# Output product of the eight sample rows in fp32 with four column groups, fourth in its stage

## The chip, the cores and the metric

The kernel runs on one core of a Trainium2 chip. The metric is the device time of one execution in microseconds (us); lower is better. The engines spoken of are TensorE (PE, with its weight loads shown as PEld), VectorE (DVE), ScalarE (ACT), GpSimd (POOL) and SyncE (SP), which issues most DMAs.

## The reference, cut to what matters

One step of a decoder layer for a prompt of 1024 rows and a sample group of 8 rows, all of width 1024. The change touches the last product of the mixer and the first layer norm:

```
def merge(x, branches, w_gate_l, b_gate_l, w_branch_l, w_out_l):
    gates = jax.nn.sigmoid((x @ w_gate_l).reshape(*lead, N_BRANCH, D_MODEL) + b_gate_l)
    br = jnp.einsum('...nw,nwd->...nd', o, w_branch_l)
    return (gates * br).sum(-2) @ w_out_l          # w_out_l is 1024 x 1024, fp32

x <- LN(ALPHA * x + merge(...))                    # then the router and 16 experts, top 2
```

## The kernel before

All 1032 rows (1024 prompt, 8 sample) are kept transposed in on-chip memory. The merge stage (`merge_weight` on DVE, the loop over 32 weights on PE) makes the merged activations `mT`, feature-major: eight chunks of 128 features by 1032 rows. The stage that follows, the output stage, multiplies `mT` by `w_out`, tile by tile of 128 rows, and it is here that the change sits.

fp32 accuracy comes from a split. Each operand is written as high plus low part in fp32r, and a product takes three fp32r matmuls (`mm3`, lines 556 to 558 of the profile): high by high, high by low, low by high. For the activations the high part goes to a ring of three tiles, `mring`, and the low part `mL` is written over `mT` in place. For the weights there are `wo_hi` and `wo_lo`, one pair for each half of 512 output columns; the second half is loaded only when the merge stage is over.

`y_half(s, n)` on PE makes half n of tile s: 8 chunks of 3 matmuls, 24 in all, each streaming 512 columns, whatever the number of rows. Tiles are taken in the order of `WORDER`: position s = 0 is the sample tile with its 8 rows, s = 1 to 8 are the prompt tiles with 128 rows. The result of tile s lies in the PSUM banks `(s % 2) * 2 + n`. PE's order is written out by hand: halves (0,0), (1,0), (0,1), (1,1), and then for each s from 2 to 8: `y_half(s, 0)`, the logits of tile s-2, `y_half(s, 1)`, `x1_transposes(s - 1)`. For s = 2 the transposes of tile 0, `x1_transposes(0)`, stand between the two halves.

DVE runs `normed(s)`: it waits for semaphore `y1` (one count for each finished tile), adds the residual `xin`, takes the statistics (`bn_stats`, `bn_aggr`), and scales (ACT does the square root in between). Its last instruction raises `x1`; `x1_transposes(s)` on PE waits for `x1` to be s + 1. `merged_high` (ACT) and `merged_low` (DVE) split the tiles ahead; the tile that is wanted first is split on DVE alone by `first_tile`, seven chunks before the last merge weight and one after. The norms, logits and routing of all tiles end in the scatter of rows to the experts, and the expert stage follows.

Of the kernel before, what the change touches and what calls it, by code (L numbers as in the profile page):

```python
# [12 lines left out]
F32 = mybir.dt.float32  # L13
# [5 lines left out]
ALU = mybir.AluOpType  # L19
# [3 lines left out]
P = 128  # L23
D = 1024
KD = D // P
SEQ = 1024
NT = SEQ // P
NB = 8
TOK = SEQ + NB
# [5 lines left out]
W = 256  # L35
# [3 lines left out]
ALPHA = 2.0 ** 0.25  # L39
# [34 lines left out]
def build(nc, a):  # L74

    ctx = ExitStack()
    with ctx:
# [3 lines left out]
        def at(off, shape, dt=F32):  # L81
# [5 lines left out]
        GOES_ON = {  # L87
            "hid": ("sc", 64), "h": ("sc_free", 64), "hs": ("ex", 64), "htr": ("pv", 16), "hT": ("evicted", 45),
            "xtr": ("proj", 45), "xh": ("pt0", 64), "xl": ("ks", 16), "w13h": ("kq", 8), "w13l": ("dv", 24),
            "w2h": ("sgd", 96), "w2l": ("wsplit", 64), "hl": ("mlo", 10), "dna": ("tb_mm", 2), "down": ("tb_src", 2), "ya": ("obT", 9), "yb": ("dT", 9),   # L90
            "fdma": ("lfg", 128), "selfd": ("lfg", 160), "kc": ("lfg", 192), "sinit": ("idx", 1), "self": ("wsp_m", 4), "selfs": ("tbl", 48),
            "vdma2": ("kdma0", 128), "vdma3": ("kdma1", 128), "vc0": ("lfg", 704), "vc1": ("vc1", 0),
            "plg": ("po_mm", 6), "lgT": ("oDn", 6), "sel16": ("fb", 1),
# [4 lines left out]
        def S(name):  # L98
            name = GOES_ON.get(name, (name, 0))[0]
            if name not in sems:  # L100
                sems[name] = ctx.enter_context(nc.semaphore(name))
            return sems[name]
# [15 lines left out]
        mT = at(MT, [P, KD, TOK])  # L118
# [102 lines left out]
        dT = at(RING, [P, 2, TOK])  # L221
# [3 lines left out]
        ps = ctx.enter_context(nc.psum_tensor("ps", [P, 8, 512], F32))  # L225
# [65 lines left out]
        WORDER = RORDER  # L291
# [4 lines left out]
        wo_lo = [at(OT + OB, [P, KD, 512], F32R), at(XT, [P, KD, 512], F32R)]  # L296
        wo_hi = [at(QK, [P, KD, 512], F32R), at(XT + 16384, [P, KD, 512], F32R)]
        mL = at(MT, [P, KD, TOK], F32R)
        mring = at(QK + 16384, [P, 3, KD, P], F32R)
# [10 lines left out]
        xin = at(OT + 3 * OB, [P, 2, D])  # L310
# [99 lines left out]
        def emit_sp2(sp):  # L410
# [22 lines left out]
            def load_x(s):  # L433
                t = WORDER[s]
                r = rows(t)
                sp.dma_start(xin[0:r, s % 2, :], a["x"][t * P:t * P + r, :]).then_inc(S(f"xin{s % 2}"), 16)

            load_x(0)
            load_x(1)
# [95 lines left out]
            for s in range(NT + 1):  # L535
                t = WORDER[s]
                r = rows(t)
                sp.dma_start(acc[0:r, s, 0:D], a["yd"][t * P:t * P + r, :]).then_inc(S(f"yg{s}"), 16)
            for s in range(NT + 1):
                t = WORDER[s]  # L540
# [11 lines left out]
        def emit_pe2(pe, mm, tr):  # L552

            def mm3(out, hi, lo, mhi, mlo, start, stop):

                mm(out, hi, mhi, start=start, stop=False)  # L556
                mm(out, hi, mlo, start=False, stop=False)  # L557
                return mm(out, lo, mhi, start=False, stop=stop)  # L558
# [72 lines left out]
            for j in range(4 * KD):  # L631
                n, ch, u = j // KD, j % KD, j % 2
                branch, slot = MERGED[n], OUT_SLOT[MERGED[n]]
                pe.wait_ge(S("wsplit"), 2 * j + 2)
                hi, lo = wH[u], wL[:, u, :]
                for c in range(3):
                    q = 3 * j + c
                    s = ((u + c) % 2) * 2
                    tk = slice(c * CH, (c + 1) * CH)
                    pe.wait_ge(S("mp"), q + 1)  # L640
                    for k in range(KD):
                        w = slice(k * P, (k + 1) * P)
                        m = mm3(ps[:, s, 0:CH], hi[:, w], lo[:, w], xH[:, k, tk], xL[:, k, tk], k == 0, k == KD - 1)
# [9 lines left out]
            def y_half(s, n):  # L653
                t = WORDER[s]
                r = rows(t)
                if s >= 2:
                    pe.wait_ge(S("z"), s - 1)
                pe.wait_ge(S("mlo"), s + 2 if s else 1)
                if s == 0 and n == 0:
                    pe.wait_ge(S("sgd"), 95)  # L660
                if n == 0:
                    pe.wait_ge(S("wo0s"), 8)
                for k in range(KD):
                    if s == 0 and n == 0 and k == KD - 1:
                        pe.wait_ge(S("mlo"), 2)
                    if n == 1 and s == 0:
                        pe.wait_ge(S("wo1s"), k + 1)
                    if s == NT and n == 1 and k == 5:
                        positions(1)
                    m = mm3(ps[0:r, (s % 2) * 2 + n, :], mring[:, s % 3, k, 0:r], mL[:, k, t * P:t * P + r],  # L670
                            wo_hi[n][:, k, :], wo_lo[n][:, k, :], k == 0, k == KD - 1)
                if n == 1:
                    m.then_inc(S("y1"), 1)

            def batch_of(s):
                return sum(s >= b1 for _, b1 in BATCHES)
# [38 lines left out]
                mm(ps[:, 6 + b % 2, 144:144 + w], rt["before"][:], m_, start=True, stop=True)  # L715
                mm(ps[:, 6 + b % 2, 256:256 + w], rt["ones2"][:], m_, start=True, stop=True).then_inc(S("pos"), 1)

            y_half(0, 0)
            y_half(1, 0)
            y_half(0, 1)  # L720
            y_half(1, 1)
            for s in range(2, NT + 1):
                y_half(s, 0)
                if s == 2:
                    x1_transposes(0)
                else:
                    if s == 3:
                        logits(0)
                    part_logits(s - 2)
                if s == 7:  # L730
                    pe.wait_ge(S("rc"), 112)
                    positions(0)
                y_half(s, 1)
                if s == 2:
                    part_logits(0)
                else:
                    logits(s - 2)
                x1_transposes(s - 1)
# [67 lines left out]
        def emit_act2(act):  # L806
# [32 lines left out]
            def merged_high(s):  # L839
                t = WORDER[s]  # L840
                r = rows(t)
                if s >= 3:
                    act.wait_ge(S("y1"), s - 2)
                act.copy(mring[:, s % 3, :, 0:r], mT[:, :, t * P:t * P + r]).then_inc(S("mhi"), 1)

            act.wait_ge(S("merged"), 1)
            merged_high(1)
            for k in range(KD):
                act.wait_ge(S(f"wo1_{k // 4}"), 16)
                act.copy(wo_hi[1][:, k, :], wo_raw[1][:, k, :]).then_inc(S("wo1h"), 1)  # L850
            merged_high(2)

            def evict_x1T(s):
                r = rows(WORDER[s])
# [25 lines left out]
            for s in range(NT + 1):  # L880
                if s == 2:
                    evict_x1T(0)
                if s >= 2:
                    evict_logits(s - 2)
                    evict_x1T(s - 1)
                act.wait_ge(S("var"), s + 2)
                act.activation(rv[:, 1:2], rv[:, 0:1], ACT.Sqrt).then_inc(S("sd"), 1)
                if s + 3 <= NT:
                    merged_high(s + 3)
                if s == 5:  # L890
                    scores(0)
                if s == 7:
                    scores(1)
# [104 lines left out]
        def emit_dve2(dve, link, out_high, last_item):  # L998
# [151 lines left out]
                    split_out_weights(j - 3 * KD)  # L1150

            def first_tile(chunks):
                t = WORDER[0]
                r = rows(t)
                hi, m = mring[:, 0, chunks, 0:r], mT[:, chunks, t * P:t * P + r]
                link(dve.tensor_copy(hi, m))
                dve.tensor_tensor(mL[:, chunks, t * P:t * P + r], m, hi.bitcast(F32), ALU.subtract).then_inc(S("mlo"), 1)

# [8 lines left out]
            def merged_low(s):  # L1167
                t = WORDER[s]
                r = rows(t)
                dve.wait_ge(S("mhi"), s)  # L1170
                m = mT[:, :, t * P:t * P + r]
                dve.tensor_tensor(mL[:, :, t * P:t * P + r], m, mring[:, s % 3, :, 0:r].bitcast(F32), ALU.subtract).then_inc(S("mlo"), 1)

            merged_low(1)
            dve.memset(rt["ones2"][:], 1.0)
            dve.memset(cmp[:], 0.0)
            dve.memset(rv[:], 1.0)
# [7 lines left out]
            for k in range(KD):  # L1185
                dve.wait_ge(S("wo1h"), k + 1)
                dve.tensor_tensor(wo_lo[1][:, k, :], wo_raw[1][:, k, :], wo_hi[1][:, k, :].bitcast(F32), ALU.subtract
                                  ).then_inc(S("wo1s"), 1)
            merged_low(2)

            R = rt

            def normed(s):
                r = rows(WORDER[s])
                dve.wait_ge(S(f"xin{s % 2}"), 16 * (s // 2 + 1))
                dve.wait_ge(S("y1"), s + 1)
                z = acc[0:r, s, 0:D]
                for n in range(2):
                    m = dve.scalar_tensor_tensor(z[:, n * 512:(n + 1) * 512], xin[0:r, s % 2, n * 512:(n + 1) * 512], ALPHA,
                                                 ps[0:r, (s % 2) * 2 + n, :], ALU.mult, ALU.add)  # L1200
                link(m)
                dve.sem_inc(S("z"), 1)
                for c in range(2):
                    m = dve.bn_stats(st12[0:r, c, :], z[:, c * 512:(c + 1) * 512])
                link(m)
                link(dve.bn_aggr(mv2[0:r, :], st12[0:r].rearrange("p c s -> p (c s)")))
                dve.tensor_scalar(rv[0:r, 0:1], mv2[0:r, 1:2], EPS, None, ALU.add).then_inc(S("var"), 1)
                dve.wait_ge(S("wo"), 48)
                link(dve.scalar_tensor_tensor(z, z, mv2[0:r, 0:1], ln1[0][0:r, :], ALU.subtract, ALU.mult))
                dve.wait_ge(S("sd"), s + 2)  # L1210
                link(dve.reciprocal(rv[0:r, 0:1], rv[0:r, 1:2]))
                dve.scalar_tensor_tensor(z, z, rv[0:r, 0:1], ln1[1][0:r, :], ALU.mult, ALU.add).then_inc(S("x1"), 1)
# [118 lines left out]

            for s in range(NT + 1):
                normed(s)
                if s + 3 <= NT:
                    merged_low(s + 3)
                if s == 5:
                    choose(0)
                if s == 6:
                    place(0)
                if s == 7:  # L1340
                    choose(1)
                    place(1)
# [1183 lines left out]
```

## Time and profile before

| | us |
|---|---|
| median of 3 runs | 1388.04 (1387.4 to 1389.52) |
| the profiled execution | 1387.05 |
| its span in the trace | 1385.1 |
| PE busy | 1284.9 (93%) |
| output stage, PE's first to last half | 887.2 to 1000.2 |

Times inside the trace count from the start of the span. 1.95 us of the profiled execution lie outside the span. A matmul's row shows its start and its duration; since matmuls are pipelined, the distance from one start to the next is what a matmul costs, and the duration holds a tail of some 0.2 us beside it. A matmul with plain fp32 operands appears as two records.

### The profile page before, as it was taken

Reading aid. Unit: us, or ns where it says so; the run is one execution under the profiler, and the core shown is the slowest. Engines: PE = TensorE matmul, PEld = TensorE weight load, DVE = VectorE, ACT = ScalarE, POOL = GpSimd, SP = SyncE. Lnnn points to the kernel's source line nnn. Section 1 sums busy time; section 2 is a strip of 40 time slices with the busy share of each in tenths; the row PEclk is TensorE's granted clock in tenths of the full one; section 3 lists DMA queues with packets and bytes.
Section 4 is the critical chain, followed back from the end, with each engine's and each line's share of the span. In section 5 each row is a group of like instructions: output and inputs, shape, how many; then the busy total and the mean of one; then the engine's idle time right before and its main releaser. Section 6 shows DMA issues by size and latency. Waiting matters only on the chain.

```text
span 1385.1 us, 20400 instructions
## 1 busy us (share of the span) xinstructions
PE 1284.9 (93%) x7866; PEld 1088.2 (79%) x7866; DVE 880.8 (64%) x1441; ACT 577.3 (42%) x895; POOL 233.1 (17%) x213
## 2 busy tenths in 40 slices
PE   6999999998999999999999999999939999999970
PEld 4788657784589999999888999877738778888850
DVE  3574454434657767766333444566789899999967
ACT  3453564324631111111111111212237788988867
POOL 0200000007022322321111000000357212121230
PEclk9999999999999999999999999999959999999995
DMA  8123301002056665555564423312499996778986
GB/s 245 34 106 115 132 1 37 24 1 92 1 164 187 212 197 188 179 183 180 174 235 162 164 71 121 137 63 92 152 348 367 361 282 227 265 269 282 411 232 244
DMA packets 75428, 240.24 MB, mean 173 GB/s; under 512 B 17093, under 2 KB 27556, under 8 KB 61502
## 3 DMA queue, kind: packets, MB, share of 16 engines
q1 hardware_dynamic: 48598, 160.80, 32.4%
q0 software_dynamic: 18032, 61.31, 14.9%
q10 hardware_dynamic: 8704, 16.84, 3.4%
q8 instruction: 63, 1.03, 0.3%
q14 instruction: 31, 0.25, 0.1%
HBM read 215.65 MB, written 65.76 MB: 203 GB/s over the span
## 4 chain that ended last, share of the span: by engine, by line
PE 79%; DVE 5%; ACT 4%; DMA 3%; issue 2%; SPq 0%; DVEq 0%; POOLq 0%; ACTq 0%
PE ps L556 19%; PE ps L558 18%; PE ps L557 18%; PE ps L1576 5%; PE ps L1600 3%; PE ps L1601 3%; PE ps L1602 3%; PE ps L1707 3%; PE ps L1747 2%; DMA b<-in_w 2%; PE ps L598 1%; DVE b L1346 1%; ACT b L994 1%; ACT b L990 1%; ACT b L906 1%
## 5 line engine op out<-in xcount | busy, mean ns | idle before, releaser
L556 PE MATMUL ps<-b,b 128*128 128x344 f32 (+2 forms) x1488 | 524.5, 353 | 4.0 <-DVE b L1387 1.9
L558 PE MATMUL ps<-b,b 128*128 128x344 f32 (+2 forms) x1488 | 514.5, 346 | 0.0
L557 PE MATMUL ps<-b,b 128*128 128x344 f32 (+2 forms) x1488 | 514.3, 346 | 0.0
L556 PEld LDWEIGHTS ps<-b,b 128*128 128x128 f32 (+1 forms) x1488 | 278.5, 187 | 38.0 <-issue 12.1
L558 PEld LDWEIGHTS ps<-b,b 128*128 128x128 f32 (+1 forms) x1488 | 278.2, 187 | 24.3
L557 PEld LDWEIGHTS ps<-b,b 128*128 128x128 f32 (+1 forms) x1488 | 278.5, 187 | 20.9
L836 ACT ACTIVATE b<-ps,b 128x344 f32<-128x344 f32 x96 | 52.6, 548 | 391.7 <-PE ps L558 391.6
L1346 DVE TENSOR_TENSOR b<-b,b 128x2048 fp32r<-128x2048 f32 x64 | 146.6, 2292 | 17.6 <-ACT b L906 14.0
L1132 DVE TENSOR_TENSOR b<-b,ps 128x344 f32<-128x344 f32 x72 | 36.8, 512 | 176.3 <-PE ps L558 169.8
L1576 PE MATMUL ps<-b,b 128*128 128x128 f32 (+1 forms) x782 | 115.5, 280 | 26.6 <-DMA b<-tmp_xs 12.2
L1576 PEld LDWEIGHTS ps<-b,b 128*128 128x128 f32 (+1 forms) x782 | 91.3, 143 | 51.6 <-DMA b<-tmp_xs 12.3
L906 ACT CAST b<-b 128x2048 fp32r<-128x2048 f32 x64 | 123.5, 1932 | 8.8 <-DMA b<-in_w 5.8
L1600 PE MATMUL ps<-b,b 128*128 128x512 f32 (+1 forms) x320 | 122.8, 384 | 2.6 <-DVE b L2036 2.4
L1601 PE MATMUL ps<-b,b 128*128 128x512 f32 (+1 forms) x320 | 120.2, 376 | 0.0
L1602 PE MATMUL ps<-b,b 128*128 128x512 f32 (+1 forms) x320 | 119.5, 373 | 0.0
L1450 POOL DMA_INDIRECT tmp_yd<-b,b x32 | 65.3, 2041 | 218.0 <-ACT b L940 100.6
L1434 POOL DMA_INDIRECT tmp_xs<-b,b x36 | 49.7, 1380 | 272.8 <-issue 255.5
L2028 DVE TENSOR_TENSOR b<-b,b 128x1024 fp32r<-128x1024 f32 x40 | 48.9, 1223 | 67.8 <-ACT b L1880 66.6
L1382 DVE TENSOR_TENSOR b<-b,b 128x2048 fp32r<-128x2048 f32 x32 | 73.1, 2284 | 1.4 <-ACT b L948 1.4
L2184 DVE CUSTOM_DVE_ANT_0 b<-ps,b 128x128 f32<-128x128 f32 (+7 forms) x64 | 45.9, 755 | 42.4 <-PE ps L1707 21.4
L1600 PEld LDWEIGHTS ps<-b,b 128*128 128x128 f32 x320 | 60.8, 190 | 15.2 <-issue 4.1
L1880 ACT CAST b<-b 128x1024 fp32r<-128x1024 f32 x40 | 42.0, 1049 | 67.4 <-PE ps L1602 55.8
(289 smaller groups left out, 1506.3 us busy)
## 6 DMA issues: line engine op xcount, KB each, us to landing
b<-in_w SPq DMA_DIRECT2D x96, 1024.0 KB
b<-in_w_merge SPq DMA_DIRECT2D x32, 640.5 KB, 4.0
tmp_xs<-b ACTq DMA_DIRECT2D x32, 514.0 KB
b<-tmp_xs SPq DMA_DIRECT2D x32, 514.0 KB
b<-in_w_in SPq DMA_DIRECT2D x8, 1024.0 KB, 7.4
b<-in_xT SPq DMA_DIRECT2D x4, 1024.0 KB, 11.9
b<-in_w_out SPq DMA_DIRECT2D x4, 1024.0 KB, 8.1
b<-in_x SPq DMA_DIRECT2D x8, 512.0 KB, 4.1
```

Of the source, the lines that this page charges most:

```text
L556: mm(out, hi, mhi, start=start, stop=False)
L557: mm(out, hi, mlo, start=False, stop=False)
L558: return mm(out, lo, mhi, start=False, stop=stop)
L836: act.activation(sg[:, q % 2, :], ps[:, (q % 2) * 2, 0:CH], ACT.Sigmoid, bias=bias).then_inc(S("sgd"), 1)
L906: act.copy(w13_hi[w13_slot(m)][:].rearrange("p k n -> p (k n)"), w13_raw[m % 4][:].rearrange("p k n -> p (k n)")).then_inc(S("w13h"), 1)
L1346: dve.tensor_tensor(lo, raw, hi.bitcast(F32), ALU.subtract).then_inc(S("w13l"), 1)
L1382: dve.tensor_tensor(lo, raw, hi.bitcast(F32), ALU.subtract).then_inc(S("w2l"), 1)
L1450: pool.indirect_dma_start(a["yd"], bass.IndirectOffsetOnAxis(rt["to"][:, q % 8:q % 8 + 1], 0), yo[q % 4][:], None, bounds_check=TOK - 1, o ...
L1576: return nc.tensor.transpose(out, in_, ident[0:n, 0:n])
L1600: mm(ps[:, j % 2, 0:cw], hi, whi, start=(k == 0), stop=False)
L1601: mm(ps[:, j % 2, 0:cw], hi, wlo, start=False, stop=False)
L1602: m = mm(ps[:, j % 2, 0:cw], lo, whi, start=False, stop=(k == KD - 1))
```

## The change

The sample tile no longer goes through `mm3`. A new function `y_sample` makes its whole 1024 output columns in plain fp32: the stationary operand is `mT` itself, 128 features by 8 rows, and the moving operands are `wo_hi` and then `wo_lo`, 256 columns each, read as fp32. The array's columns are used in four groups of 32: group g holds the output columns 256 g to 256 g + 255 at PSUM partitions 32 g to 32 g + 7 of bank 4. That is 8 chunks x 2 parts x 4 groups = 64 matmuls.

It is placed fourth: (1,0), (2,0), (1,1), `y_sample`, then the loop over s, which skips `y_half(2, 0)` as already made. The prompt tiles' banks become `((s + 1) % 2) * 2 + n`. `y1` counts tile 1 first and then the sample, so `normed(0)`, which is still the first on DVE, waits for `y1` of 2. It now adds the residual in four instructions of 8 x 256 instead of two of 8 x 512, and `load_x` of the sample tile becomes four DMAs, one for each group. `first_tile` now splits tile 1 (128 rows) instead of the sample tile (8 rows), and `merged_low(3)` and `merged_high(3)` are made ahead of the loop instead of inside its first round.

```diff
-                sp.dma_start(xin[0:r, s % 2, :], a["x"][t * P:t * P + r, :]).then_inc(S(f"xin{s % 2}"), 16)
+                if r < P:
+                    for g in range(4):
+                        sp.dma_start(xin[32 * g:32 * g + r, s % 2, 0:W], a["x"][t * P:t * P + r, g * W:(g + 1) * W]).then_inc(S(f"xin{s % 2}"), 16)
...
             def y_half(s, n):
...
-                if s >= 2:
+                if s >= 3:
                     pe.wait_ge(S("z"), s - 1)
-                pe.wait_ge(S("mlo"), s + 2 if s else 1)
-                if s == 0 and n == 0:
+                pe.wait_ge(S("mlo"), s + 1 if s >= 2 else 1)
+                if s == 1 and n == 0:
                     pe.wait_ge(S("sgd"), 95)
...
-                    m = mm3(ps[0:r, (s % 2) * 2 + n, :], mring[:, s % 3, k, 0:r], mL[:, k, t * P:t * P + r],
+                    m = mm3(ps[0:r, ((s + 1) % 2) * 2 + n, :], mring[:, s % 3, k, 0:r], mL[:, k, t * P:t * P + r],
                             wo_hi[n][:, k, :], wo_lo[n][:, k, :], k == 0, k == KD - 1)
...
+            def y_sample():
+                pe.wait_ge(S("wo1s"), KD)
+                for k in range(KD):
+                    for i, w_ in enumerate((wo_hi, wo_lo)):
+                        for g in range(4):
+                            m = mm(ps[32 * g:32 * g + NB, 4, 0:W], mT[:, k, SEQ:TOK], w_[g // 2][:, k, g % 2 * W:g % 2 * W + W].bitcast(F32),
+                                   start=(k == 0 and i == 0), stop=(k == KD - 1 and i == 1))
+                m.then_inc(S("y1"), 1)
...
-            y_half(0, 0)
             y_half(1, 0)
-            y_half(0, 1)
+            y_half(2, 0)
             y_half(1, 1)
+            y_sample()
             for s in range(2, NT + 1):
-                y_half(s, 0)
+                if s > 2:
+                    y_half(s, 0)
                 if s == 2:
                     x1_transposes(0)
...
             def first_tile(chunks):
-                t = WORDER[0]
+                t = WORDER[1]
...
             def normed(s):
-                dve.wait_ge(S(f"xin{s % 2}"), 16 * (s // 2 + 1))
-                dve.wait_ge(S("y1"), s + 1)
+                dve.wait_ge(S(f"xin{s % 2}"), 16 * (s // 2 + 1) + (48 if s % 2 == 0 else 0))
+                dve.wait_ge(S("y1"), max(2, s + 1))
...
+                if r < P:
+                    for g in range(4):
+                        m = dve.scalar_tensor_tensor(z[:, g * W:(g + 1) * W], xin[32 * g:32 * g + r, 0, 0:W], ALPHA,
+                                                     ps[32 * g:32 * g + r, 4, 0:W], ALU.mult, ALU.add)
```

PE's instructions around `x1_transposes(0)` before the change: the last two matmuls of `y_half(2, 0)`, the eight transposes of the sample tile (the wait `x1` is for `normed(0)`), and the first of `y_half(2, 1)`.

```order
L557 MATMUL ps<-b_41280_168,b_156672_173 128x512
L558 MATMUL ps<-b_140288_170,b_66048_172 128x512
L1576 MATMUL ps<-b_196624_65,b_99072_179 128x8 [waits wo,x1]
L1576 MATMUL ps<-b_196624_65,b_99072_179 128x8 x7
L556 MATMUL ps<-b_16384_171,b_156672_173 128x512 [waits mlo,z]
```

The same place after the change (`b_66048_51` is `mT`, `b_140288_170` and `b_16384_171` are `wo_hi`, `b_41280_168` and `b_0_169` are `wo_lo`).

```order
L684 MATMUL ps<-b_41280_168,b_66048_51 8x256 x2
L684 MATMUL ps<-b_0_169,b_66048_51 8x256 x2
L1595 MATMUL ps<-b_196624_65,b_99072_179 128x8 [waits wo,x1]
L1595 MATMUL ps<-b_196624_65,b_99072_179 128x8 x7
L560 MATMUL ps<-b_16384_171,b_156672_173 128x512 [waits mlo]
```

The transposes of the sample tile, which had halves (1,0), (1,1) and (2,0) between them and the end of the sample's product or inside it, now follow directly behind that product.

DVE's instructions at the start of `normed(0)` before the change: the split of the second half of the weights, `merged_low(2)`, and the residual of the sample tile.

```order
L1187 TENSOR_TENSOR b_0_169<-b_0_167,b_16384_171 128x512 [waits wo1h] x7
L1172 TENSOR_TENSOR b_66048_172<-b_66048_51,b_156672_173 128x8x128 [waits mhi]
L1199 SCALAR_TENSOR_TENSOR b_99072_179<-b_57792_180,ps 8x512 [waits y1,xin0]
L1199 SCALAR_TENSOR_TENSOR b_99072_179<-b_57792_180,ps 8x512
L1204 BN_STATS b_138208_256<-b_99072_179 8x6 [waits dve_chain]
```

The same place after the change; the split ahead of it is now that of tile 3.

```order
L1201 TENSOR_TENSOR b_0_169<-b_0_167,b_16384_171 128x512 [waits wo1h] x7
L1186 TENSOR_TENSOR b_66048_172<-b_66048_51,b_156672_173 128x8x128 [waits mhi]
L1214 SCALAR_TENSOR_TENSOR b_99072_179<-b_57792_180,ps 8x256 [waits y1,xin0]
L1214 SCALAR_TENSOR_TENSOR b_99072_179<-b_57792_180,ps 8x256 x3
L1223 BN_STATS b_138208_256<-b_99072_179 8x6 [waits dve_chain]
```

The order of DVE's steps stays; two instructions became four, and the count of `y1` that the first of them waits for rose from 1 to 2.

## Rows read from the trace of the kernel before

**Rows 1.** The page, part 1: busy time, share of the span, instructions.

```profile
PE 1284.9 (93%) x7866; PEld 1088.2 (79%) x7866; DVE 880.8 (64%) x1441; ACT 577.3 (42%) x895; POOL 233.1 (17%) x213
```

**Rows 2.** Stretches: length, busy us of PE, PEld, DVE, ACT, POOL, granted clock, DMA.

```profile
887.20:915.00 27.80, 27.80 (x123) 17.66 (x120) 20.16 (x39) 9.70 (x15) 0.00 (x0) 1.00 0.52 191
1000.20:1018.00 17.80, 7.44 (x63) 5.91 (x61) 14.87 (x83) 12.45 (x14) 7.43 (x7) 0.66 0.94 363
```

**Rows 3.** Timeline of PE: start, duration, first matmul of each part of the output stage.

```profile
887.22 0.40 PE L556 MATMUL ps<-b,b 128*8 128x512 f32 x1
...
892.77 0.39 PE L556 MATMUL ps<-b,b 128*128 128x512 f32 x1
...
898.31 0.39 PE L556 MATMUL ps<-b,b 128*8 128x512 f32 x1
...
903.80 0.39 PE L556 MATMUL ps<-b,b 128*128 128x512 f32 x1
...
915.00 0.66 PE L1576 MATMUL ps<-b,b 8*128 8x8 f32 x8
```

**Rows 4.** Timeline of PE: plain fp32 matmuls in four column groups.

```profile
63.96 1.09 PE L1592 MATMUL ps<-b,b 128*8 128x65 f32 x64
...
73.76 0.28 PE L1602 MATMUL ps<-b,b 128*128 128x260 f32 x1
74.18 1.93 PE L1592 MATMUL ps<-b,b 128*8 128x128 f32 x64
...
699.86 1.48 PE L598 MATMUL ps<-b,b 128*32 128x256 f32 x18
...
719.12 1.07 PE L598 MATMUL ps<-b,b 128*32 128x256 f32 x16
```

**Rows 5.** Timeline of DVE, `normed(0)`; and by form, 128 x 256 out of PSUM.

```profile
904.08 1.27 DVE L1199 SCALAR_TENSOR_TENSOR b<-b,ps 8x512 f32<-8x512 f32 x2 [2.77 <-PE ps L558]
...
908.59 1.27 DVE L1212 SCALAR_TENSOR_TENSOR b<-b,b,b 8x1024 f32<-8x1024 f32 x1
```

```profile
L2126 DVE TENSOR_SCALAR b<-ps 128x256 f32<-128x256 f32 x16 | 6.8, 424 | 41.4 <-PE ps L1576 41.1
```

**Rows 6.** Timeline of DVE and of PE: the last tile's norm and transposes.

```profile
1005.33 1.28 DVE L1212 SCALAR_TENSOR_TENSOR b<-b,b,b 128x1024 f32<-128x1024 f32 x1
```

```profile
1006.67 1.97 PE L1576 MATMUL ps<-b,b 128*128 128x128 f32 x8 [1.93 <-DVE b L1212]
```

**Rows 7.** Timeline of PE: full and half speed.

```profile
10.73 3.60 PE L1592 MATMUL ps<-b,b 128*8 128x128 f32 x64 [10.73 <-DMA b<-in_w_in]
16.77 0.77 PE L1600 MATMUL ps<-b,b 128*128 128x512 f32 x1 [2.44 <-DVE b L2036]
...
22.46 0.53 PE L1601 MATMUL ps<-b,b 128*128 128x512 f32 x1
22.83 0.39 PE L1602 MATMUL ps<-b,b 128*128 128x512 f32 x1
...
1000.23 1.07 PE L1576 MATMUL ps<-b,b 128*128 128x128 f32 x8
```

**Rows 8.** Timeline of DVE around `first_tile`; and by form, the widest split.

```profile
876.72 0.18 DVE L1156 CAST b<-b 128x56 fp32r<-128x56 f32 x1
...
878.09 0.51 DVE L1132 TENSOR_TENSOR b<-b,ps 128x344 f32<-128x344 f32 x1 [0.93 <-PE ps L558]
...
882.82 0.51 DVE L1132 TENSOR_TENSOR b<-b,ps 128x344 f32<-128x344 f32 x1 [3.67 <-PE ps L558]
```

```profile
L1007 DVE TENSOR_TENSOR b<-b,b 128x1280 fp32r<-128x1280 f32 x32 | 47.8, 1493 | 1.1
```

**Rows 9.** Timeline of DVE and of SP: splits and loads ahead of the stage.

```profile
889.85 1.23 DVE L1172 TENSOR_TENSOR b<-b,b 128x1024 fp32r<-128x1024 f32 x1 [0.65 <-ACT b L844]
...
897.57 2.50 DVE L1187 TENSOR_TENSOR b<-b,b 128x512 fp32r<-128x512 f32 x4 [1.36 <-ACT b L850]
```

```profile
864.42 0.71 SPq L436 DMA_DIRECT2D b<-in_x  x2
```

More of the change, by code:

```diff
@@ L89, in build @@
             "xtr": ("proj", 45), "xh": ("pt0", 64), "xl": ("ks", 16), "w13h": ("kq", 8), "w13l": ("dv", 24),
-            "w2h": ("sgd", 96), "w2l": ("wsplit", 64), "hl": ("mlo", 10), "dna": ("tb_mm", 2), "down": ("tb_src", 2), "ya": ("obT", 9), "yb": ("dT", 9),
+            "w2h": ("sgd", 96), "w2l": ("wsplit", 64), "hl": ("mlo", 9), "dna": ("tb_mm", 2), "down": ("tb_src", 2), "ya": ("obT", 9), "yb": ("dT", 9),
             "fdma": ("lfg", 128), "selfd": ("lfg", 160), "kc": ("lfg", 192), "sinit": ("idx", 1), "self": ("wsp_m", 4), "selfs": ("tbl", 48),
@@ L435, in load_x @@
                 r = rows(t)
-                sp.dma_start(xin[0:r, s % 2, :], a["x"][t * P:t * P + r, :]).then_inc(S(f"xin{s % 2}"), 16)
+                if r < P:
+                    for g in range(4):
+                        sp.dma_start(xin[32 * g:32 * g + r, s % 2, 0:W], a["x"][t * P:t * P + r, g * W:(g + 1) * W]).then_inc(S(f"xin{s % 2}"), 16)
+                else:
+                    sp.dma_start(xin[:, s % 2, :], a["x"][t * P:t * P + r, :]).then_inc(S(f"xin{s % 2}"), 16)
             load_x(0)
@@ L663, in y_half @@
                 for k in range(KD):
-                    if s == 0 and n == 0 and k == KD - 1:
+                    if s == 1 and n == 0 and k == KD - 1:
                         pe.wait_ge(S("mlo"), 2)
-                    if n == 1 and s == 0:
+                    if n == 1 and s == 1:
                         pe.wait_ge(S("wo1s"), k + 1)
@@ L841, in merged_high @@
                 r = rows(t)
-                if s >= 3:
+                if s >= 4:
                     act.wait_ge(S("y1"), s - 2)
@@ L846, in emit_act2 @@
             act.wait_ge(S("merged"), 1)
-            merged_high(1)
+            merged_high(2)
             for k in range(KD):
@@ L850, in emit_act2 @@
                 act.copy(wo_hi[1][:, k, :], wo_raw[1][:, k, :]).then_inc(S("wo1h"), 1)
-            merged_high(2)
+            merged_high(3)
             def evict_x1T(s):
@@ L887, in emit_act2 @@
                 act.activation(rv[:, 1:2], rv[:, 0:1], ACT.Sqrt).then_inc(S("sd"), 1)
-                if s + 3 <= NT:
+                if s and s + 3 <= NT:
                     merged_high(s + 3)
@@ L1152, in first_tile @@
             def first_tile(chunks):
-                t = WORDER[0]
+                t = WORDER[1]
                 r = rows(t)
-                hi, m = mring[:, 0, chunks, 0:r], mT[:, chunks, t * P:t * P + r]
+                hi, m = mring[:, 1, chunks, 0:r], mT[:, chunks, t * P:t * P + r]
                 link(dve.tensor_copy(hi, m))
@@ L1169, in merged_low @@
                 r = rows(t)
-                dve.wait_ge(S("mhi"), s)
+                dve.wait_ge(S("mhi"), s - 1)
                 m = mT[:, :, t * P:t * P + r]
                 dve.tensor_tensor(mL[:, :, t * P:t * P + r], m, mring[:, s % 3, :, 0:r].bitcast(F32), ALU.subtract).then_inc(S("mlo"), 1)
-            merged_low(1)
+            merged_low(2)
             dve.memset(rt["ones2"][:], 1.0)
@@ L1188, in emit_dve2 @@
                                   ).then_inc(S("wo1s"), 1)
-            merged_low(2)
+            merged_low(3)
             R = rt
@@ L1194, in normed @@
                 r = rows(WORDER[s])
-                dve.wait_ge(S(f"xin{s % 2}"), 16 * (s // 2 + 1))
-                dve.wait_ge(S("y1"), s + 1)
+                dve.wait_ge(S(f"xin{s % 2}"), 16 * (s // 2 + 1) + (48 if s % 2 == 0 else 0))
+                dve.wait_ge(S("y1"), max(2, s + 1))
                 z = acc[0:r, s, 0:D]
-                for n in range(2):
-                    m = dve.scalar_tensor_tensor(z[:, n * 512:(n + 1) * 512], xin[0:r, s % 2, n * 512:(n + 1) * 512], ALPHA,
-                                                 ps[0:r, (s % 2) * 2 + n, :], ALU.mult, ALU.add)
+                if r < P:
+                    for g in range(4):
+                        m = dve.scalar_tensor_tensor(z[:, g * W:(g + 1) * W], xin[32 * g:32 * g + r, 0, 0:W], ALPHA,
+                                                     ps[32 * g:32 * g + r, 4, 0:W], ALU.mult, ALU.add)
+                else:
+                    for n in range(2):
+                        m = dve.scalar_tensor_tensor(z[:, n * 512:(n + 1) * 512], xin[0:r, s % 2, n * 512:(n + 1) * 512], ALPHA,
+                                                     ps[0:r, ((s + 1) % 2) * 2 + n, :], ALU.mult, ALU.add)
                 link(m)
@@ L1333, in emit_dve2 @@
                 normed(s)
-                if s + 3 <= NT:
+                if s and s + 3 <= NT:
                     merged_low(s + 3)
```

## The prediction

> **What bounds the kernel now.** I read the page first: PE is busy 93% of the span [rows 1]. The change sits in one stage, so the next view is the table of stretches. From 887.2 to 915.0, PE is busy for all 27.80 us at a granted clock of 1.00 [rows 2]: here each us of PE's work, and each us that PE waits, moves the end. Then the timeline of PE says what these 27.8 us are made of [rows 3]. The sample's halves start at 887.22 and 898.31 and last 892.77 - 887.22 = 5.55 and 903.80 - 898.31 = 5.49 us, 11.04 together, for eight rows. What is left is three full halves, 27.78 - 11.04 = 16.74 us (5.58 each). The transposes of the sample tile start at 915.00 with no wait. The last view is DVE's chain between product and transposes: `normed(0)` starts at 904.08, right when half (0,1) ends, and its last instruction ends at 908.59 + 1.27 = 909.86 [rows 5]. So this chain has 5.1 us in hand before PE comes to the transposes. That margin is what the new order uses up.
>
> **The part that shrinks.** Before: 48 fp32r matmuls, 11.04 us. After: 64 plain fp32 matmuls of 256 columns, in 16 rounds of four groups. The trace has this form three times [rows 4]. 32 matmuls (8 rounds; 64 records, two each) took 1.09 us at 65 columns and 1.93 us at 128: 0.84 us for 63 more columns in 8 rounds, 1.67 ns per column and round, and a tail of 0.22 us. At 256 columns that is 0.427 us a round; the third round of L598 bears it out, 1.48 - 1.07 = 0.41. Sixteen rounds: 6.83 us, 7.05 with the tail. Bounds: 6.6 (16 x 0.41) and 1.93 x 4 = 7.7 (twice the columns, twice the rounds, the fixed part scaled too). The entry from full matmuls into groups cost 74.18 - 73.76 = 0.42 us in place of one step of 0.12; that is the upper end, nothing is the lower; I take 0.1, since the sample's projection at 74.18 had just changed weights and banks as well. Taken alone, this edit is worth 11.04 - 6.93 = 4.1 us.
>
> The Trainium skill ("TensorEngine Tiling (Array Packing)", Key Properties) says that a switch of tiling mode drains TensorE. With the 0.3 us of the row above for that drain the sum below would be 0.2 us larger. The trace agrees that there is something to pay, and it is small.
>
> **The wait that comes in.** `x1_transposes(0)` now stands directly behind `y_sample` and waits for all of `normed(0)`, which cannot begin before the sample's last matmul. From the point where PE could have gone on to DVE's start it is 0.28 us, tail and signal (903.80 to 904.08) [rows 3, 5]; then the chain, 909.86 - 904.08 = 5.78 us; plus what four residual instructions cost over two. One of 128 x 256 out of PSUM takes 424 ns [rows 5], and two neighbours overlap by some 0.06 us, so four are 1.5 us instead of 1.27: +0.23 us. At the last tile PE starts 0.06 us after the norm's last instruction (1005.33 + 1.28 to 1006.67) [rows 6]. Together 0.28 + 6.01 + 0.06 = 6.35 us, 6.1 of them behind the last matmul's end. Nothing else is in PE's queue: half (2,0), which used to cover this chain, has been made earlier. Behind the wait lie the transposes, half (2,1) and the whole rest of the stage.
>
> The sum to the transposes: 16.74 (three full halves, (1,0), (2,0), (1,1)) + 0.1 + 6.83 + 6.35 = 30.02 us, against 27.78. **The transposes come 2.2 us later**: 4.1 saved, 6.35 waited.
>
> **The clock behind the wait.** PE has then stood still for 6.1 us. At the end of the stage the same eight transposes took 1.07 us at 1000.23 and 1.97 us at 1006.67 [rows 6, 7], behind a last wait of 1.93 us in a stretch in which PE works 7.44 of 17.80 us; the granted clock of that stretch is 0.66 on the mean [rows 2], so it fell there from 2.4 to 1.2 GHz. An unbroken 6.1 us is a longer standstill than that last wait. So I expect half speed at the restart. How long it lasts, the start of the program shows: work resumed at 16.77 and went in steps of 0.43 us until 22.46, 13 steps, and then at full speed, some 5.9 us later [rows 7]. The same here: the transposes (0.6 us) lose 0.4, which leaves 4.8 us, or 11 matmuls at 0.43 where 5.55 / 24 = 0.231 is normal: 11 x 0.20 = 2.2. **Together 2.6 us.** Bounds: nothing if the clock holds, and 4.2 us if slow time is counted from the first work at 10.73 (9.4 us of work up to 22.6; 19 matmuls x 0.20 + 0.4, rounded).
>
> The Trainium skill ("TensorE: Matmul & The Clock Gate", Why this matters for your kernels) warns that an idle gap in mid-kernel brings the clock back to its lower level. It speaks against this change. By a rule without it the sum would end at +2.2, with it at +4.8; the row at 1006.67 agrees with it.
>
> **What costs nothing.** `first_tile` takes 128 columns a chunk instead of 8. Two instructions of 896 columns, at the 1.49 us of a 1280-column split, are at most 2.1 us from 876.72, so DVE's next product moves from 878.09 by at most 0.8 us; PE is two products ahead of it, and the one after waits 3.67 us for PE [rows 8]. The second part, one chunk, ends before 889.85, and half (1,0) wants it only for its last chunk at about 892. `merged_low(2)` ends at 891.1, before half (2,0) at 892.8, and the last weight split ends at 900.1, before the last chunk of half (1,1) at 903 and `y_sample` at 904 [rows 9]. The four small DMAs of `load_x` start at 864.42 in place of one, 23 us before the stage. On SP they push only the next `load_x`; the weight loads at 887 wait for the merge anyway. The loads of later `xin` move with `z`, and tile 2 needs its own 10 us later. `normed(1)` now follows `normed(0)` at once and ends near 923, PE wants it near 926 or, with the clock held, 923.8: covered, by under 1 us in the second case. From half (3,0) on the rhythm is the old one, so the delay goes whole to the end.
>
> **Sum.** +2.2 + 2.6 = +4.8 us. The profiled execution, 1387.05 (1385.1 in the span, 1.95 around it), would be 1391.9. It lies 1.0 below the median of the runs; the forecast is the median plus the difference, **1392.8 us**.
>
> **Rivals.** (a) *The clock holds* over the wait: +2.2, 1390.2. For it: the earlier fall came in a stretch of thin work, not after one gap. Against: in that stretch there was at least some work. 12%. (b) *The groups do not run side by side* at 256 columns with weights from two buffers: 64 x 0.427 = 27 us, +20, about 1413. The three rows speak against it. 3%. (c) *Faster: the wait is covered.* If DVE's chain were not what PE waits for, only the 4.1 us of saved work would count: 1384. It decides at a chain of 4.1 us from last matmul to transposes: below that the saving wins. The rows give 6.35, the chain alone 6.01, so it would need the order on PE to be other than printed. 5%. (d) *The delay is given back*: between 1000 and 1018 the DMA engines are 94% busy [rows 2]; if the scatters' and weights' traffic bound that stretch and did not shift, part of the 4.8 would vanish and the time would be near 1390. Nearly all of it is set off by this stage's own steps, so it shifts. 5%. The forecast keeps 75%.
>
> **Range and chances.** 0.2% is 2.8 us, about what a measurement of this kernel can tell from no change. The low end is (a) on the profiled time, 1387.05 + 2.2 = 1389.3. The high end is 1388.04 + 2.2 + 4.2 + 1.1 (product 0.87, entry 0.2) = 1395.5. Slower by more than 0.2% holds when the clock falls: 0.71 of the forecast's 0.75, all of (b), 0.04 of (a) and (d): 0.78. Within: 0.17. Faster: 0.05.
>
> **What would show it.** In the profile after: L684 with 128 records from about 904 to 911; a wait of PE of some 6 us before the 8 x 8 transposes, released by the last DVE instruction of the norm; these transposes near 917.2; matmuls at 0.43 us steps behind them for 4 to 6 us; everything from `y_half(3,0)` on 4.8 us later. It would be wrong if PE has no gap there, if the steps behind the gap are 0.24 at once, or if L684's rounds are far from 0.43 us.

## The result and the profile after

| | before | after |
|---|---|---|
| median | 1388.04 us (1387.15 to 1389.52, 5 runs) | 1394.57 us (1393.14 to 1396.28, 5 runs) |
| span of the profiled execution | 1385.1 us | 1392.4 us |
| ratio, 95% interval | | 1.0039 [1.0027, 1.0051] |

The change makes the kernel slower, by 0.27% to 0.51%, which is 3.8 to 7.1 us, 5.4 in the middle. The medians differ by 6.5 us; the same kernel in a second group of runs gave 1.0040 [1.0027, 1.0053] with medians 4.7 us apart. So 5.4 is the number to explain.

The table of stretches of the changed kernel first: to the sample tile's transposes, from there to the end of the output stage, and the stretch behind it. Columns as in [rows 2]; the granted clock is the third number from the end.

```profile
886.80:917.10 30.30, 23.91 (x202) 16.79 (x200) 15.80 (x34) 7.85 (x12) 0.00 (x0) 0.93 0.44 157
917.10:1005.10 88.00, 87.98 (x503) 70.50 (x504) 57.88 (x161) 18.39 (x32) 8.64 (x8) 0.96 0.31 103
1005.10:1023.10 18.00, 7.76 (x62) 6.12 (x61) 15.08 (x84) 12.45 (x14) 7.69 (x7) 0.60 0.95 365
```

Where PE was busy for all of 27.80 us before [rows 2], it is now idle for 6.4 of 30.3. The timeline of PE shows it, with the first half at the top.

```profile
886.84 0.40 PE L560 MATMUL ps<-b,b 128*128 128x512 f32 x1
...
903.61 7.09 PE L684 MATMUL ps<-b,b 128*8 128x256 f32 x128
917.12 1.02 PE L1595 MATMUL ps<-b,b 8*128 8x8 f32 x8 [6.41 <-DVE b L1231]
918.07 0.80 PE L560 MATMUL ps<-b,b 128*128 128x512 f32 x1
918.66 0.63 PE L561 MATMUL ps<-b,b 128*128 128x512 f32 x1
...
922.50 0.63 PE L561 MATMUL ps<-b,b 128*128 128x512 f32 x1
922.93 0.56 PE L562 MATMUL ps<-b,b 128*128 128x512 f32 x1
923.32 0.39 PE L560 MATMUL ps<-b,b 128*128 128x512 f32 x1
...
927.29 0.48 PE L560 MATMUL ps<-b,b 128*128 128x512 f32 x1
...
1035.41 1.97 PE L1595 MATMUL ps<-b,b 128*128 128x128 f32 x8 [12.38 <-DMA b<-tmp_xs]
```

The sample product is one row of 7.09 us where two halves took 11.04 [rows 3]. Behind it PE waits 6.41 us, released by the last instruction of the norm (L1231, which was L1212). Then the matmuls go in steps of 0.43 us up to 922.93 and in steps of 0.23 from 923.32. The granted clock of the slow stretch is 0.50, that is 1.2 instead of 2.4 GHz:

```profile
917.20:923.20 6.00, 6.00 (x20) 4.91 (x21) 5.72 (x10) 1.25 (x3) 0.00 (x0) 0.50 0.28 93
```

The wait is the whole of DVE's chain, as its timeline shows:

```profile
910.85 1.70 DVE L1214 SCALAR_TENSOR_TENSOR b<-b,ps 8x256 f32<-8x256 f32 x4 [9.91 <-PE ps L684]
912.70 1.28 DVE L1223 BATCH_NORM_STATS2 b<-b 8x6 f32<-8x512 f32 x2
...
914.31 1.26 DVE L1228 SCALAR_TENSOR_TENSOR b<-b,b,b 8x1024 f32<-8x1024 f32 x1
...
915.79 1.27 DVE L1231 SCALAR_TENSOR_TENSOR b<-b,b,b 8x1024 f32<-8x1024 f32 x1
```

Since the first half begins at another time in each profile (885.80 to 888.82 over all of them, 887.22 to 888.56 for the kernel before alone), the stages are best compared by their own length, from the first half's first matmul. Half (3,0) began at 922.45 before, read from the same view:

```profile
922.45 0.48 PE L556 MATMUL ps<-b,b 128*128 128x512 f32 x1
```

| us | before | after |
|---|---|---|
| first half to the sample's transposes | 915.00 - 887.22 = 27.78 | 917.12 - 886.84 = 30.28 |
| from there to half (3,0) | 922.45 - 915.00 = 7.45 | 927.29 - 917.12 = 10.17 |
| from there to the first expert transposes | 1030.35 - 922.45 = 107.90 | 1035.41 - 927.29 = 108.12 |
| sum | 143.13 | 148.57 |
| from there to the end of the span | 354.75 | 356.99 |

The stage, from the first half to the first expert transposes, is 5.4 us longer: 2.5 from saving and wait, 2.7 from the slow steps, 0.2 elsewhere. The start of the expert stage at 1030.35 was seen in this row of the timeline before, and the second profile of the changed kernel has it at 1035.41 too, 148.35 behind its first half.

```profile
1030.35 1.97 PE L1576 MATMUL ps<-b,b 128*128 128x128 f32 x8 [12.16 <-DMA b<-tmp_xs]
```

### The profile page after: what moved, and what is told of

The parts are those of the page before. It is cut to its first block, busy times and chain, and to the rows that moved or that the text cites. A ratio compares the mean times of both kernels' runs of the same rounds, so it can differ in the third digit from the quotient of the medians.

```text
span 1392.4 us, 20561 instructions
## 1 busy us (share of the span) xinstructions
PE 1286.1 (92%) x7946; PEld 1090.9 (78%) x7946; DVE 881.9 (63%) x1442; ACT 576.5 (41%) x894; POOL 233.4 (17%) x213
## 3 DMA queue, kind: packets, MB, share of 16 engines
q8 instruction: 63, 1.03, 0.3%
## 4 chain that ended last, share of the span: by engine, by line
PE 79%; DVE 5%; ACT 4%; DMA 3%; issue 2%; POOL 0%; SPq 0%; POOLq 0%; DVEq 0%; ACTq 0%
PE ps L560 18%; PE ps L562 18%; PE ps L561 18%; PE ps L1595 5%; PE ps L1619 3%; PE ps L1620 3%; PE ps L1621 3%; PE ps L1726 3%; PE ps L1766 2%; DMA b<-in_w 2%; PE ps L602 1%; ACT b L1008 1%; ACT b L1004 1%; ACT b L920 1%; PE ps L1758 1%
## 5 line engine op out<-in xcount | busy, mean ns | idle before, releaser
L560 PE MATMUL ps<-b,b 128*128 128x344 f32 (+1 forms) x1472 | 520.3, 353 | 4.1 <-issue 2.1
L562 PE MATMUL ps<-b,b 128*128 128x344 f32 (+1 forms) x1472 | 509.8, 346 | 0.0
L561 PE MATMUL ps<-b,b 128*128 128x344 f32 (+1 forms) x1472 | 509.7, 346 | 0.0
L560 PEld LDWEIGHTS ps<-b,b 128*128 128x128 f32 x1472 | 278.2, 189 | 36.5 <-issue 12.7
L562 PEld LDWEIGHTS ps<-b,b 128*128 128x128 f32 x1472 | 277.8, 189 | 22.6
L561 PEld LDWEIGHTS ps<-b,b 128*128 128x128 f32 x1472 | 278.2, 189 | 19.1
L1595 PEld LDWEIGHTS ps<-b,b 128*128 128x128 f32 (+1 forms) x782 | 91.6, 144 | 57.7 <-DMA b<-tmp_xs 12.5
L1619 PEld LDWEIGHTS ps<-b,b 128*128 128x128 f32 x320 | 60.8, 190 | 15.2 <-issue 4.0
```

Of the source, the lines that this page charges most:

```text
L1595: return nc.tensor.transpose(out, in_, ident[0:n, 0:n])
L1619: mm(ps[:, j % 2, 0:cw], hi, whi, start=(k == 0), stop=False)
```

## The experiments

Theory: the sample's norm, which nothing covers any more, holds PE for 6.4 us; that is more than the product saves; and the standstill brings the clock down, which costs another 2.6. The rivals: the plain fp32 groups themselves are dear; the wait alone costs the time; the expert stage was slowed.

### The changed kernel once more, and two more profiles of the kernel before

No edit. For the changed kernel:

> The changed kernel as it is, once more, beside the others of this group. In its first profile the half (3,0) came 4.84 us later than before (927.29 against 922.45) and the span ended 7.3 us later; the theory (wait 6.4, saving 4.1, half speed behind the wait) accounts for the first number only. Theory A, the change costs about 5 us and the other 2 us are scatter of the expert stage: half (3,0) is again 4.8 to 5.2 us late, and the distance from the first expert transposes to the end of the span differs from the first profile by 1 us or more, or lies near that of the kernel before (354.8 us). Rival B, the change also slows the expert stage: that distance is again near 357 us.

Measured: 1394.40 us, ratio 1.0040 [1.0027, 1.0053]. The wait is 6.41 us again, and half (3,0) starts 40.5 us behind the first half, as in the first profile (40.45). The stretch from the sample's transposes to half (3,0) took 10.20 us, against 10.17. From the first expert transposes to the end of the span: 1391.5 - 1035.41 = 356.1 us, 0.9 below the first profile and 1.3 above the kernel before, which decides neither for A nor for B. For the kernel before:

> The kernel before, for one more profile. From the first transposes of the expert stage to the end of the span its first profile shows 354.8 us, while the changed kernel and three variants show 356.1, 357.0, 356.1, 356.1 and 357.5. If that is scatter of the expert stage, this profile lies near 356 too; if the change itself slows the expert stage, it lies again near 354.8.

> The kernel before once more, a second look at the same distance: near 356 us if it is scatter, near 354.8 us if the change slows the expert stage.

```profile
1031.52 0.69 PE L1576 MATMUL ps<-b,b 128*128 128x128 f32 x2 [12.12 <-DMA b<-tmp_xs]
```

The two profiles of it, executions of 1389.31 and 1389.82 us, give 1387.3 - 1031.51 = 355.8 and 1387.7 - 1031.52 = 356.2 us. The output stage took 142.95 and 143.10. So the first profile before, with 354.75, was on the short side; the two profiles of the changed kernel, 356.99 and 356.1, lie 0.9 us above the mean of the three before (355.6). The versions that follow widen this picture. In the seven profiles in which PE's clock stayed up behind the sample's product, the last stretch took 354.75 to 356.2 us; in the four in which it fell there (twice the changed kernel; the product twice, with 357.5; the transposes behind the next half, with 358.2) it took 356.1 to 358.2. The whole times show no such excess: by the ratio the changed kernel is 5.4 us slower, as its stage is, the version with 358.2 is 3.9 us slower, as its stage is, and the one with 357.5 is 10.4 us slower where its stage is 12.1 us longer. So an expert stage slowed by the 2 us of the first pair of profiles is not borne out; an effect of about 1 us stays open. The output stage repeats within 0.25 us, and it is the better measure.

### The same product, third

```diff
             def y_sample():
-                pe.wait_ge(S("wo1s"), KD)
                 for k in range(KD):
+                    pe.wait_ge(S("wo1s"), k + 1)
...
             y_half(2, 0)
-            y_half(1, 1)
             y_sample()
+            y_half(1, 1)
...
-                dve.wait_ge(S("y1"), max(2, s + 1))
+                dve.wait_ge(S("y1"), s + 1)
```

> The sample product goes third, ahead of half (1,1), which then covers the norm of the sample tile; the wait for the second half's weights is taken chunk by chunk. Main theory: the product starts at 898.4 and ends at 905.2, half (1,1) ends at 910.8, the norm of the sample ends at 911.5, so PE waits 0.7 us instead of 6.4 and its clock stays at 2.4 GHz; the 8 x 8 transposes start near 911.5 where they started at 915.0 before: 3.5 us faster than the kernel before, some 1384.5, and 9 to 10 us faster than the changed kernel. Rival, the plain fp32 product in groups, the bank layout or the split of tile 1 are what cost the time: still slower than before by several us.

Measured: 1386.59 us, ratio 0.9978 [0.9967, 0.9989]: faster than the kernel before, by 3.1 us. The timeline of PE, from the first half to half (3,0):

```profile
885.80 0.40 PE L560 MATMUL ps<-b,b 128*128 128x512 f32 x1
...
897.02 7.09 PE L684 MATMUL ps<-b,b 128*8 128x256 f32 x128
...
910.52 0.66 PE L1595 MATMUL ps<-b,b 8*128 8x8 f32 x8 [0.64 <-DVE b L1231]
...
917.98 0.48 PE L560 MATMUL ps<-b,b 128*128 128x512 f32 x1
```

The product is the same row of 7.09 us. Only its place has changed: half (1,1) lies over the norm, the wait is 0.64 us, and the transposes take 0.66 us, full speed. They come 24.72 us after the first half, against 27.78 before and 30.28 in the changed kernel, and half (3,0) 32.18, against 35.23 and 40.45. 8.3 us of difference between the same matmuls in two orders rule out that the groups, the banks or the split of tile 1 cost the time. The gain over before is 3.06 us and not 3.5, for the most part since the norm of the sample is longer than I had reckoned (below).

### Work inside the wait

```diff
             y_sample()
+            for i in range(22):
+                mm(ps[:, 5, :], mring[:, 2, i % KD, :], wo_hi[0][:, i % KD, :], start=True, stop=True)
```

> 22 full fp32r matmuls with a result that nothing reads are put behind the sample product, 5.1 us of work inside the wait of 6.4. Clock theory: the transposes start at the same time as in the changed kernel (917.1), but with a wait of only some 1.3 us and at full speed, the steps behind them are 0.24 us at once, and half (3,0) comes 2.6 us earlier than in the changed kernel: 2.5 us faster than it. Rival, the slow steps behind the wait have another cause (cold operands, DVE or ACT at the same memory), or the wait alone costs the time: no change, and slow steps stay.

Measured: 1391.48 us, ratio 1.0017 [1.0007, 1.0026], against 1.0040 [1.0027, 1.0053] of the changed kernel in the same group: 3.2 us faster by the ratios, 2.9 by the medians, with 22 more matmuls.

```profile
885.89 0.40 PE L560 MATMUL ps<-b,b 128*128 128x512 f32 x1
...
909.68 5.28 PE L736 MATMUL ps<-b,b 128*128 128x512 f32 x22
916.16 0.66 PE L1597 MATMUL ps<-b,b 8*128 8x8 f32 x8 [1.20 <-DVE b L1233]
916.75 0.50 PE L560 MATMUL ps<-b,b 128*128 128x512 f32 x1
917.09 0.40 PE L561 MATMUL ps<-b,b 128*128 128x512 f32 x1
...
923.61 0.48 PE L560 MATMUL ps<-b,b 128*128 128x512 f32 x1
```

The transposes come 30.27 us after the first half, as in the changed kernel (30.28), but take 0.66 us instead of 1.02, and the matmuls behind them go in steps of 0.24 us at once. To half (3,0) it is 7.45 us, the value of the kernel before, instead of 10.17. The granted clock is 1.00 where it was 0.50:

```profile
916.20:921.00 4.80, 4.80 (x26) 4.01 (x27) 4.52 (x9) 1.25 (x3) 0.00 (x0) 1.00 0.33 116
```

So the 2.72 us were the clock, at 1.2 instead of 2.4 GHz; DVE and ACT worked at the same memory in both versions (4.52 of 4.80 us here, 5.72 of 6.00 there for DVE). The standstill brought it down, since work without use in the same place keeps it up. What is left, 1.0017, is the wait minus the saving: 2.5 us in the stage.

### The product twice

```diff
-                for k in range(KD):
+                for k in list(range(KD)) * 2:
                     for i, w_ in enumerate((wo_hi, wo_lo)):
```

> The 64 matmuls of the sample product are issued twice, the second set starting the sums anew. If a round of four groups costs 0.427 us as reckoned, the product ends 6.8 us later and everything behind it moves by 6.8 us; the wait and the half-speed stretch stay as they are: 6.8 us slower than the changed kernel. If the groups run at less than full overlap in steady state, more; if the first set is slow for its entry alone, less than 6.8.

Measured: 1400.15 us, ratio 1.0075 [1.0060, 1.0089].

```profile
902.57 14.00 PE L684 MATMUL ps<-b,b 128*8 128x256 f32 x256
922.98 0.70 PE L1595 MATMUL ps<-b,b 8*128 8x8 f32 x5 [6.41 <-DVE b L1231]
```

14.00 - 7.09 = 6.91 us for 16 more rounds, 0.432 us each, where 0.427 was reckoned; the wait behind it is 6.41 again. The stage takes 1041.04 - 885.80 = 155.2 us, 6.8 more than the changed kernel (148.4), as expected; the stretch from the transposes to half (3,0) is 10.15 us, the slow steps again. The whole time is only 5.8 us above the changed kernel by the medians, 4.9 by the ratios; their intervals allow the 6.8, but do not show it. The rounds overlap as they should; the tail of 0.2 us is paid once.

### The transposes behind the next half

```diff
-                if s == 2:
-                    x1_transposes(0)
-                else:
+                if s > 2:
                     if s == 3:
                         logits(0)
                     part_logits(s - 2)
...
                 if s == 2:
+                    x1_transposes(0)
                     part_logits(0)
```

> The changed kernel with the transposes of the sample tile moved behind half (2,1), which then covers the norm. Main theory: the chain of norms is what PE waits for, and only its first link is covered: the transposes start near 917, but their eviction by ACT stands behind the root of tile 1's norm (near 921), so the logits start near 922 and the transposes of tile 1 wait for the second norm until 923, against 926.4 in the changed kernel. With both waits the clock may still fall: half (3,0) comes 2.5 us earlier than in the changed kernel if the clock stays, and 1 us earlier or none if it falls. Rival, that a covered first transpose is all that is needed: half (3,0) near 923, 4 us or more earlier than in the changed kernel, and the saving of 4.1 us begins to show.

Measured: 1393.0 us, ratio 1.0028 [1.0015, 1.0040]: slower than the kernel before; from the changed kernel, with 1.0040 [1.0027, 1.0053], the whole time does not tell it apart, but the stage below does. Timeline of PE:

```profile
919.09 0.66 PE L1594 MATMUL ps<-b,b 8*128 8x8 f32 x8 [0.65 <-DVE b L1230]
923.55 0.40 PE L711 MATMUL ps<-b,b 128*32 128x8 f32 x16 [3.80 <-ACT b L871]
924.98 1.97 PE L1594 MATMUL ps<-b,b 128*128 128x128 f32 x8 [1.03 <-DVE b L1230]
926.60 0.78 PE L560 MATMUL ps<-b,b 128*128 128x512 f32 x1
927.18 0.63 PE L561 MATMUL ps<-b,b 128*128 128x512 f32 x1
```

The first link is covered but for 0.65 us, and the wait moves on to the next: the logits wait 3.80 us for ACT's eviction, which stands in ACT's queue behind the square root of the following tile's norm (at 922.25) and a cast of 1.03 us, and the transposes of tile 1 wait 1.03 us for that norm. The clock falls here too (1.97 us for eight transposes, steps of 0.43). The stage's first half started at 888.82, so half (3,0) comes after 37.8 us: 2.7 earlier than in the changed kernel, but its own slow steps give 1.1 of that back, and the whole stage is 146.94 us, 1.5 less than the changed kernel and 3.9 more than before. The rival, a covered first transpose is enough, falls: the chain of norms as a whole starts too late. My own split was off in that I had the start of half (3,0) carry the loss of a fallen clock, while most of it came inside that half.

### Third, with the transposes inside a half

```diff
                     if s == NT and n == 1 and k == 5:
                         positions(1)
+                    if s == 2 and n == 1 and k == 2:
+                        x1_transposes(0)
...
-                if s == 2:
-                    x1_transposes(0)
-                else:
+                if s > 2:
```

> The version with the sample product third, and the eight transposes of the sample tile put inside half (2,1), behind its first two chunks. In the version without this PE waited 0.64 us for the norm. Main theory: six matmuls, 1.4 us, now lie in that place, the transposes start without a wait, and half (3,0) comes 0.6 us earlier after the stage's start (31.5 us behind it instead of 32.2). Rival: the eviction by ACT or the norm of tile 1 is the next thing late, and half (3,0) comes no earlier. In the whole time 0.6 us cannot be told from no change; against the kernel before 3 to 4 us faster.

> The version with the sample product third once more, beside the one above: again some 3 us (0.2%) faster than the kernel before; first half to first expert transposes 140.0 us, the kernel before 143.1. From there to the end, 355 to 358 us as in all profiles so far.

Measured: 1385.75 us, ratio 0.9980 [0.9970, 0.9989], and for the version without this edit, once more, 1387.48 us, 0.9988 [0.9980, 0.9997]. By that ratio the latter gained 1.7 us (0.4 to 2.8) and not the 3 expected, though its stage is shorter by 2.9 us again. Timeline of PE, the inside version:

```profile
912.48 0.66 PE L1595 MATMUL ps<-b,b 8*128 8x8 f32 x8
913.07 0.50 PE L560 MATMUL ps<-b,b 128*128 128x512 f32 x1
...
918.55 0.48 PE L560 MATMUL ps<-b,b 128*128 128x512 f32 x1
```

No wait is left, and half (3,0) comes 918.55 - 887.08 = 31.47 us after the first half instead of 32.18. The stage takes 139.3 us against 140.2 (140.0 in the first profile of the version without) and 143.1 before. In the whole time the two versions cannot be told apart. Both are faster than the kernel before: the version without in both groups of runs, the inside version in the one group in which it ran. From the first expert transposes to the end it was 355.8 and 355.9 us.

| version | stage, us | waits of PE before half (3,0) | ratio to before |
|---|---|---|---|
| before | 143.1 | none | 1 |
| changed (fourth) | 148.6, 148.4 | 6.41 | 1.0039, 1.0040 |
| changed, work in the wait | 145.6 | 1.20 | 1.0017 |
| changed, transposes behind the half | 146.9 | 0.65, 3.80, 1.03 | 1.0028 |
| changed, product twice | 155.2 | 6.41 | 1.0075 |
| third | 140.0, 140.2 | 0.64 | 0.9978, 0.9988 |
| third, transposes inside the half | 139.3 | none | 0.9980 |

## Why the prediction was right

It forecast 1392.8 us in a range of 1389.3 to 1395.5, with slower as the likely outcome; the median was 1394.57. Of the difference of 5.4 us by the ratio it had 4.8; of the missing 0.6, 0.3 lie in the wait and the entry into the product, 0.1 in the clock and 0.2 behind half (3,0). Point by point:

- **The product**: 7.05 us forecast from the columns' rows [rows 4], 7.09 measured, 6.91 for a second set. The entry from full matmuls took 0.32 us from start to start (903.29 to 903.61) where 0.23 is usual: 0.09, with 0.1 forecast. The Trainium skill ("TensorEngine Tiling (Array Packing)", Key Properties) has a mode switch drain TensorE; this row shows a tenth of a us for it here, not the 0.3 of the row at 74.18.
- **The wait**: 6.35 us forecast from where PE could have gone on, of which 6.1 idle; 6.41 idle measured. This is the term that was mis-sized. The four residual instructions took 1.70 us and not 1.5 (1.27 before, [rows 5]), so each costs its full 0.42 us or a little more, without the overlap that I had taken off, and DVE began 0.15 us behind the product's end. Together with the term above, the transposes came 2.5 us later and not 2.2. The version with the product third was held by the same norm, which is why it gained 3.06 and not 3.5 us.
- **The clock**: 2.6 us forecast, 2.72 measured (7.45 against 10.17), and the run with work in the wait shows that it is the clock. PE worked at half speed from 917.12 to 923.32, 6.2 us, where I had 5.9 from the start of the program [rows 7]; 12 matmuls went in slow steps, with 11 forecast. That it came so near is in part luck: the length was read from one other place, and in the version with the transposes behind the half, half speed ended 5.4 us after PE's work resumed (923.55 to 928.9). The Trainium skill ("TensorE: Matmul & The Clock Gate", Why this matters for your kernels) warns against gaps between bursts of matmuls for this reason, and the 2.72 us agree with it. Rival (a), the clock holds, is out.
- **What was to cost nothing**: `first_tile`'s two instructions took 2.1 us, the upper bound, and DVE's next product began right behind them, as the timeline of DVE shows: 8.37 us ahead of the stage's first half, where it was 9.13 before. That is 0.76 us later, with at most 0.8 forecast; PE did not wait. The four loads of the residual were issued at 864.09 in 1.34 us. Behind half (3,0) the rest of the stage took 108.12 and 107.87 us against 107.90. All of that was covered.

```profile
876.35 1.08 DVE L1170 CAST b<-b 128x896 fp32r<-128x896 f32 x1
877.46 1.09 DVE L1171 TENSOR_TENSOR b<-b,b 128x896 fp32r<-128x896 f32 x1
878.47 0.51 DVE L1146 TENSOR_TENSOR b<-b,ps 128x344 f32<-128x344 f32 x1
```

- **Rivals (b), (c) and (d)**: the groups ran side by side; the wait was not covered; nothing was given back. The saving in (c) exists, though, and the version with the product third collects three quarters of it (3.1 of 4.1 us), because there the norm lies under half (1,1).

## What to carry to other kernels

When a step is made faster and moved in one edit, price its consumers' chain at the new place: here 4.1 us were saved on PE, and 6.4 us of another engine's work, formerly covered by the two halves between it and its consumer, were laid bare by the order alone. A wait can also cost slow steps behind it: here one of 6.41 us did, and one of 3.80 us with little work ahead of it; those of 0.64 and 1.20 us did not. Put other work there, or better, make the step one place earlier, so that a part that does not depend on it stands behind. And compare stages from their own first instruction: here that repeated within 0.3 us, while whole runs of the kernel before lay up to 9 us apart.

## What the runs showed of the hardware

In the version with the transposes behind the next half, the clock fell inside the wait of 3.80 us. The eight small transposes ahead of that wait, and behind one of 0.65 us, still ran at a granted clock of 1.00, and before the wait ended, with the logits and the third wait still to come, it was 0.50:

```profile
919.10:919.70 0.60, 0.60 (x8) 0.56 (x8) 0.60 (x2) 0.00 (x0) 0.00 (x0) 1.00 0.00 0
922.30:923.50 1.20, 0.00 (x0) 0.00 (x0) 1.17 (x2) 1.20 (x3) 0.00 (x0) 0.50 0.74 280
```

Half speed ended at 928.9 there, 3.9 us behind the last wait, after five slow steps. Full matmuls with a result that nobody reads kept the clock up and made the kernel some 3 us faster than the same kernel without them (3.2 by the ratios, 2.9 by the medians).
